# Mixture of experts: expert rows through a table in DRAM, gathered per token, instead of a product per item

**Profiler page.** How to read it: one execution, slowest core, us unless ns; L and a number is a source line. 1 busy time by engine, 2 the same in 40 slices (tenths; PEclk the granted TensorE clock), 3 DMA queues, 4 the chain that set the end, 5 groups by cost and what they waited for, 6 DMA issues and landing times.

```text
span 2095.3 us, 28841 instructions
## 1 busy us (share of the span) xinstructions
PE 2010.5 (96%) x12128; PEld 1113.1 (53%) x12128; DVE 659.9 (31%) x1436; ACT 379.0 (18%) x784; POOL 111.1 (5%) x94
## 2 busy tenths in 40 slices
PE   6999998999998999999989888999999999999998
PEld 5577775667774866777756544232323233333332
DVE  3255112345202474343549844010101010101112
ACT  3212103212102222243420012010101010101101
POOL 0000000000000000000006520000000000000000
PEclk9999999999999999999998988999999999999999
DMA  8245565334476222333322124889898989797973
GB/s 312 81 161 201 201 254 230 120 131 191 161 274 281 81 81 114 148 147 154 121 100 121 41 101 191 326 336 369 336 376 328 382 330 370 311 402 314 400 292 154
DMA packets 41645, 472.71 MB, mean 226 GB/s; under 512 B 4676, under 2 KB 6340, under 8 KB 8040
## 3 DMA queue, kind: packets, MB, share of 16 engines
q1 hardware_dynamic: 39008, 465.44, 55.8%
q10 hardware_dynamic: 2568, 6.31, 0.9%
HBM read 470.68 MB, written 1.06 MB: 225 GB/s over the span
## 4 chain that ended last, share of the span: by engine, by line
PE 88%; DVE 6%; DMA 4%; ACT 1%; issue 1%; ACTq 0%; SPq 0%; DVEq 0%
PE bank L896 20%; PE bank L549 14%; PE bank L926 11%; PE bank L848 7%; PE bank L860 3%; PE bank L712 3%; PE bank L541 3%; PE bank L534 3%; PE bank L718 3%; DMA arena<-in_wgu 2%; PE bank L562 2%; PE bank L976 2%; PE bank L968 2%; PE bank L1019 2%; PE bank L615 1%; PE bank L647 1%
## 5 line engine op out<-in xcount | busy, mean ns | idle before, releaser
L896 PE MATMUL bank<-arena 128*32 128x512 f32 x4096 | 452.2, 593 | 3.6 <-DMA arena<-in_wgu 3.4
L549 PE MATMUL bank<-arena 128*128 128x256 f32 x1408 | 315.7, 383 | 0.0
L896 PEld LDWEIGHTS bank<-arena 128*32 128x32 f32 x4096 | 130.4, 110 | 312.2 <-issue 296.1
L549 PEld LDWEIGHTS bank<-arena 128*128 128x128 f32 x1408 | 266.7, 192 | 54.5 <-issue 19.4
L926 PE MATMUL bank<-arena 128*32 128x512 f32 x2112 | 238.2, 595 | 0.0
L1992 DVE TENSOR_TENSOR arena<-arena,bank 128x256 f32<-128x256 f32 x64 | 26.9, 421 | 596.1 <-ACT arena L1405 541.2
L848 PE MATMUL bank<-arena 128*128 128x256 f32 x704 | 153.7, 379 | 0.1
L848 PEld LDWEIGHTS bank<-arena 128*128 128x128 f32 x704 | 133.6, 190 | 21.8 <-issue 4.1
L926 PEld LDWEIGHTS bank<-arena 128*32 128x32 f32 x2112 | 62.9, 109 | 133.3 <-issue 132.5
L1405 ACT ACTIVATE arena<-bank 128x256 f32<-128x256 f32 x64 | 24.5, 383 | 589.2 <-PE bank L896 589.2
L2206 POOL TENSOR_TENSOR arena<-arena 128x512 f32<-128x512 f32 x64 | 81.1, 1268 | 306.5 <-DVE arena L2039 304.0
(11 more groups left out here) (416 smaller groups left out, 1938.6 us busy)
## 6 DMA issues: line engine op xcount, KB each, us to landing
arena<-in_wgu SPq DMA_DIRECT2D x88, 2048.0 KB, 9.7
arena<-in_w SPq DMA_DIRECT2D x46, 2048.0 KB, 8.0
arena<-in_wdn SPq DMA_DIRECT2D x88, 1024.0 KB, 7.9
arena<-in_modw SPq DMA_DIRECT2D x24, 2048.0 KB, 10.0
arena<-in_wf SPq DMA_DIRECT2D x11, 3072.0 KB, 10.4
arena<-in_flt_deltas ACTq DMA_DIRECT2D x2, 1024.0 KB, 15.4
cst<-in_consts SPq DMA_DIRECT2D x1, 1162.0 KB, 16.6
arena<-in_x SPq DMA_DIRECT2D x1, 1024.0 KB, 5.3
```

What stands on the lines that cost most here:

```text
L549: ins = mm(bank[b][:, j * S:(j + 1) * S], w[:, col:col + P], hT[:, k, :], start=(k == 0), stop=(k == KT - 1))
L896: ins = mm(bank[w % 2][32 * j:32 * j + 32, :], hTe[:, k, TOK * b:TOK * b + TOK], wslot[c % RING][:, k, :], start=(k == 0), stop=(k == KT - ...
```

**Old kernel.**

- time, median of 3 (lowest to highest): 2093.66 us (2092.45 to 2097.27)
- the profiled execution: its time, its span: 2097.11 us, 2095.3 us
- TensorE busy, whole span: 2010.5 us (96%)
- chain that ended last, by engine: PE 88%, DVE 6%, DMA 4%, ACT 1%, issue 1%
- one item of the loop, 1590 to 1688 us: PE, DVE, ACT busy: 97.83, 11.78, 10.11 us of 98.00
- the same stretch: TensorE's granted clock, DMA busy share, GB/s: 1.00, 0.86, 352
- the last item, 1984.0 to 2082.4 us: DMA busy share, GB/s: 0.64, 255
- TensorE idle ahead of waves for gate and up weights, whole run: 3.4 us in 5 places, the longest 2.0 us

**Task.**

```python
def moe_swiglu(h, w_router, w_gate, w_up, w_down):
    logits = (h @ w_router).astype(jnp.float32)
    top_val, top_idx = lax.top_k(logits, TOP_K)
    weights = jax.nn.softmax(top_val, axis=-1)
    gates = jnp.sum(jax.nn.one_hot(top_idx, N_EXPERTS, dtype=jnp.float32) * weights[..., None], axis=-2)
    out = jnp.zeros_like(h)
    for e in range(N_EXPERTS):
        out = out + gates[..., e:e + 1] * swiglu(h, w_gate[e], w_up[e], w_down[e])
    return out
# in the block: x = x + gate * moe_swiglu(rmsnorm(x) * (1 + scale) + shift, ...); then the final rmsnorm
```

**Patch.** A table of 16 x 96 rows of 1024 f32 is laid in DRAM. Every item but the last adds the two halves of its third block (on VectorE) and writes its 96 rows to the table in three transfers, issued by ScalarE. The last item stands behind the loop as straight code; only in it are the one-hot matrix transposed and the rows returned by product. In the last item VectorE works out for each token the rows of its two experts and its gates (`token_rows`), GpSimd gathers the rows by four indirect transfers of 128 rows of 4 KB, and VectorE adds them into x (`rows_added`). An earlier transfer of 6 MB from one DRAM tensor to another fills the table during the dense feed-forward part. `gather` and its scaling are not run at the end of the last item.

```diff
@@ SyncE, behind the third load of the dense feed-forward weights
                     for i in range(2):
                         sp.dma_start(bst[i], a["b5"][:, i]).then_inc(sm["b5_landed"], 16)
+                    sp.dma_start(a["slots"].rearrange("i s d -> (i s d)").rearrange("(a b) -> a b", a=4 * P), a["w3"][0:3].rearrange("n p k -> (n p k)").rearrange("(a b) -> a b", a=4 * P))\
+                        .then_inc(sm["rows_out"], 16)
@@ TensorE
-            def expert(i):
+            def expert(i, final=False):
                 def lone():
-                    pe.wait_ge(sm["pt_ready"], i + 1)
...
                     if w == 0:
                         lone_sum()
-                        back(i)
                     else:
                         if w == 1:
-                            pe.wait_ge(sm["acc_out"], i + 2)
+                            pe.wait_ge(sm["ysb_ready"], i * 2 + 2)
                         turn(w - 1)
-                    if w == 1:
-                        turn_slots(i)
+                    if w == 1 and final:
+                        turn_slots()
...
                 turn(WAVES - 1)
-                gather(i + 1)
+                if not final:
+                    gather(i + 1)
...
-            with nc.Fori(0, items_of(pe), engines=[pe.engine], hint_back_edge=True) as i:
+            last = last_of(pe)
+            with nc.Fori(0, last, engines=[pe.engine], hint_back_edge=True) as i:
                 expert(i)
-            back(items_of(pe))
+            expert(last, True)
+            back(last)
@@ ScalarE
-            def expert(i):
+            def expert(i, final=False):
...
-                    if w == 1:
-                        act.wait_ge(sm["pt_ps"], i + 1)
+                    if w == 1 and final:
+                        act.wait_ge(sm["pt_ps"], 1)
                         F(ptb.rearrange("p a b -> p (a b)"), bank[3][:, :], ACT.Copy).then_inc(sm["pt_ready"], 1)
                 turned(WAVES - 1)
+                if not final:
+                    act.wait_ge(sm["ysb_ready"], i * 2 + 4)
+                    for rows, cols, src in ((slice(0, SLOTS), slice(0, 512), ysb[0:SLOTS, 0, :]),
+                                            (slice(0, 2 * TOK), slice(512, D), ysb[2 * TOK:P, 1, :]),
+                                            (slice(2 * TOK, SLOTS), slice(512, D), ysb[0:TOK, 1, :])):
+                        act.dma_start(a["slots"][i][rows, cols], src).then_inc(sm["rows_out"], 16)
@@ VectorE
-            def expert(i):
+            def expert(i, final=False):
                 for w in range(WAVES):
-                    if w == 3:
+                    if w == 3 and not final:
                         slots(i + 1)
+                    if w == 2 and final:
+                        token_rows(i)
+                    if w == WAVES - 2 and final:
+                        rows_added()
...
-                        taken_back(i)
-                link(v.tensor_copy(small[:, 46:48], pg.rearrange("p a b -> p (a b)")[:, bass.ds(i * 4 + 2, 2)]))
-                gathered(i + 1)
+                if not final:
+                    gathered(i + 1)
                 dve.wait_ge(sm["xdn_ps"], i * FFC + FFC)
+                dve.wait_ge(sm["rows_out"], i * (16 * 3) + 32)
                 for n in range(2):
-                    v.tensor_tensor(ysb[:, n, :], bank[4 + n][:, :], gateb[:, n * 512:(n + 1) * 512], ALU.mult)\
-                        .then_inc(sm["ysb_ready"], 1)
+                    gate = gateb[:, n * 512:(n + 1) * 512]
+                    ins = v.tensor_tensor(ysb[:, n, :], bank[4 + n][:, :], gate, ALU.mult)
+                    if not final:
+                        to, part = ((slice(2 * TOK, SLOTS), slice(SLOTS, P)), (slice(0, TOK), slice(TOK, 2 * TOK)))[n]
+                        link(ins)
+                        link(v.tensor_tensor(late[to, :], bank[4 + n][part, :], gate[part, :], ALU.mult))
+                        ins = v.tensor_tensor(ysb[to, n, :], ysb[to, n, :], late[to, :], ALU.add)
+                    ins.then_inc(sm["ysb_ready"], 1)
...
+            def token_rows(i):
...
+                dve.wait_ge(sm["rows_out"], i * (16 * 3) + 32)
+                for n, row in enumerate((one, row2)):
+                    link(v.tensor_scalar(row, row, 1.0, None, ALU.subtract))
+                    ins = v.tensor_copy(itab[:, ITEMS + 2 + 2 * n:ITEMS + 4 + 2 * n], row)
...
+                ins.then_inc(sm["row_of"], 1)
+
+            def rows_added():
+                dve.wait_ge(sm["rows_in"], 16 * 4)
+                for t in range(TT):
+                    for n, gate in enumerate((30, 36)):
+                        link(v.scalar_tensor_tensor(x[:, t, :], taken[:, n, t, :], small[:, gate + t:gate + t + 1], x[:, t, :],
+                                                    ALU.mult, ALU.add))
@@ GpSimd, at its end
+            pool.wait_ge(sm["row_of"], 1)
+            table = a["slots"].rearrange("i s d -> (i s) d")
+            for n in range(2):
+                for t in range(TT):
+                    at = ITEMS + 2 + 2 * n + t
+                    pool.indirect_dma_start(out=taken[:, n, t, :], out_offset=None, in_=table,
+                                            in_offset=bass.IndirectOffsetOnAxis(ap=itab[:, at:at + 1], axis=0))\
+                        .then_inc(sm["rows_in"], 16)
```

More of the change, by code:

```diff
@@ L192, in model @@
         small = sb("small", 96)
-        itab = ctx.enter_context(nc.sbuf_tensor("itab", [P, ITEMS + 2], mybir.dt.int32))
+        itab = ctx.enter_context(nc.sbuf_tensor("itab", [P, ITEMS + 6], mybir.dt.int32))
         def view(at, *shape):
@@ L311, in model @@
         pg = view(W + 9088, ITEMS, 4)
+        rowv = rk[:, 1, 0, 0:2, :]
+        rowm = rk[:, 1, 1, 0:2, :]
+        late = view(W + 3904, 512)
+        taken = view(W + 10752, 2, TT, D)
         uT = view(CH * 2, 8, S)
@@ L345, in model @@
                 fo_out lev_in lev_exp lev_ready lev_ps lev_used go_ps gn_ready gt_ps mix_ready
-                h_ps sil_ready hid_ready dn_ps acc_out b5_landed c5_landed s5_step s5_act c5_ready b5_ready b5_ps
+                h_ps sil_ready hid_ready dn_ps b5_landed c5_landed s5_step s5_act c5_ready b5_ready b5_ps
                 b5t_ready sv_used sv_ps cz_ready y_out sy_ps gelu_ready glu_ready tb_arg tb_ready iota_ready
-                w_ready z5_ready rt_ps rt_step rt_act items_ready oh_ready ga_ps hte_ready pt_ps pt_ready ysb_ready back_ps low_ready fin_landed stored absd_ready c_ready
+                w_ready z5_ready rt_ps rt_step rt_act items_ready oh_ready ga_ps hte_ready pt_ps pt_ready ysb_ready back_ps low_ready rows_out row_of rows_in stored absd_ready c_ready
                 x_part nstd_ready hta_ready ystd_ready ysq_ready dn_half
@@ L363, in items_of, with last_of @@
             return eng.value_load(itab[0:1, ITEMS:ITEMS + 1], min_val=EXPERTS, max_val=ITEMS - 1)
+        def last_of(eng):
+            return eng.value_load(itab[0:1, ITEMS + 1:ITEMS + 2], min_val=EXPERTS - 1, max_val=ITEMS - 2)
         @block.sync
@@ L450, in _ @@
             sp.wait_ge(sm["items_ready"], 1)
-            last = sp.value_load(itab[0:1, ITEMS + 1:ITEMS + 2], min_val=EXPERTS - 1, max_val=ITEMS - 2)
+            last = last_of(sp)
             with sp.Fori(0, last) as i:
@@ L960, in back @@
             def back(i):
-                pe.wait_ge(sm["hte_ready"], i + 1)
-                pe.wait_ge(sm["pt_ready"], i + 1)
+                pe.wait_ge(sm["pt_ready"], 1)
                 for t in range(TT):
@@ L966, in back @@
                         if t == 0:
-                            pe.wait_ge(sm["ysb_ready"], i * 2 + (n + 1))
+                            pe.wait_ge(sm["ysb_ready"], i * 2 + (n + 3))
                         mm(bank[6 - 2 * t + n][:, :], ptb[:, n, t * P:(t + 1) * P], ysb[:, n, :],
@@ L978, in gather, with turn_slots @@
                 ins.then_inc(sm["ga_ps"], 1)
-            def turn_slots(i):
-                pe.wait_ge(sm["hte_ready"], i + 1)
+            def turn_slots():
                 for n in range(2):
@@ L1463, in _ @@
                   bias=mods[:, 72 + k:73 + k]).then_inc(sm["hta_ready"], 1)
-            act.dma_start(finb, a["final"].partition_broadcast(P)).then_inc(sm["fin_landed"], 16)
+            act.dma_start(finb, a["final"].partition_broadcast(P)).then_inc(sm["rows_out"], 16)
             act.wait_ge(sm["items_ready"], 1)
-            with nc.Fori(0, items_of(act), engines=[act.engine], hint_back_edge=True) as i:
+            last = last_of(act)
+            with nc.Fori(0, last, engines=[act.engine], hint_back_edge=True) as i:
                 link.restart()
                 expert(i)
+            link.restart()
+            expert(last, True)
             F(small[0:1, 93:94], small[0:1, 95:96], ACT.Sqrt)
@@ L2063, in slots @@
                 if not isinstance(i, int):
-                    dve.wait_ge(sm["pt_ps"], i)
                     link(v.tensor_copy(small[:, 76:80], pg.rearrange("p a b -> p (a b)")[:, bass.ds(i * 4, 4)]))
```

(55 more changed lines are left out.)

**Effect.** The kernel needs nearly the same time, 0.42% less.

| | before | after |
|---|---|---|
| time, median of 13 runs (lowest to highest) | 2093.78 us (2092.45 to 2097.27) | 2085.24 us (2080.5 to 2092.11) |
| ratio, 95% interval | | 0.9958 [0.9949, 0.9967] |
| span of the profiled execution | 2095.3 us | 2078.7 us |
| expert loop, from the first lone job to the end of the last down product | 790.3 us | 774.5 us |
| TensorE idle ahead of the gate and up products | 3.4 us in 5 places | 15.4 us in 12 places |

The kernel is 8.5 us faster. 36.4 us of TensorE work had been taken off the chain. The profiled execution is one of the fastest of its kernel (2080.55 us); there the loop is 15.8 us shorter, so already in it 20.6 us of the 36.4 are missing. The runs of the changed kernel also lie further apart (11.6 us from the lowest to the highest, against 4.8 us).

The account below looks back on a forecast made before the run. The prediction took TensorE to bound the kernel in the expert loop. It took 36.4 us off the chain and gave 2 us back: 2093.66 - 36.4 + 2 = 2059 us, range 2050 to 2071 us.

Parts of the forecast that it names:

- 36.4 us of TensorE work: Expert loop and its end: `back` in eight items 29.0 us, `turn_slots` in seven 3.9 us, last gather 3.55 us come off.
- the chain: Expert loop: the chain of waits runs through TensorE, busy 97.83 of an item's 98.00 us, with `back` and `turn_slots` on it.
- beside the chain: Added work lies mostly off the chain: VectorE's half sums some 4 us against 1.29, needed some 15 us later.
- harmless at 1% of the traffic: Each item's store of 393 KB is about 1% of its traffic, in a stretch with 0.86 of DMA busy.
- The wait that would be given back: Chunk 4 lands at 1606.7 us, wave 2 would begin at 1606.6: slack used up, 0 to 1 us waiting per item.
- the code behind the loop: Leaving the loop for straight code may cost an instruction fetch like the present 1.49 us, which in turn may go.
- the 2 us given back: Total added back to the forecast time: waits for chunk 4 and a possible instruction fetch after the loop, 2 us in all.

**Why the prediction was right in direction and wrong in size.**

The forecast was 2059 us with a range of 2050 to 2071; the kernel took 2085.24 us, a gain of 8.5 us where 35 were forecast.

- Taking the back products off every item, `turn_slots` off seven and the last gather away was put at 36.4 us of TensorE work. Right: with the gate and up loads halved in both kernels, so that no weight is late, the change was worth 34.8 us (ratios 0.9818 and 0.9984).
- The work added on VectorE, GpSimd and ScalarE was put beside the chain. Nearly right. The rows were gathered in the last item at 1997 to 2002 us, landed in 7 to 13 us, and were added at 2034.41 us, without a wait of TensorE. ScalarE was late by 0.2 to 0.6 us in six items, 1.4 us in all.
- The stores into the table were taken as harmless at 1% of the traffic. They do not cause the waits for weights: with the stores left out these stayed (20.6 us in that trace). But without them the changed kernel took 2080.3 us, a ratio of 0.9921 against 0.9958 with intervals that do not touch, so they cost something, some 8 us by the medians.
- The wait that would be given back was looked for at the gate and up weights' chunk 4, issued at the end of wave 0 and needed at wave 2, and put at 0 to 1 us in each item, with the code behind the loop 2 us in all. Chunk 4 did behave so: 0.27, 0.55 and 0.66 us in three items. **The step that failed** is this term of the sum, the 2 us given back: chunk 4 was taken for the only load that the faster pace touches, and chunk 8, which wave 5 is the first to read, does not appear in the prediction. The time between chunk 8's issue and wave 5 did stay as it was (9.14 us in both traces), but the load, 9.0 to 9.3 us from issue to landing in most items before, took 11.0 to 12.0 us in most items after. The straight code of the last item cost one wait of 1.6 us, and the old one of 1.5 us behind the loop went, as was allowed for. The term "2 us in all" came to 20.6 us in the profiled execution and to 28 us by the medians.

The main cause of the outcome: the changed kernel's waves wait for gate and up chunk 8, 15.4 us of idle time ahead of the waves where it was 3.4, of which 13.6 us ahead of wave 5, and TensorE's clock falls to its lower level behind some of these waits, 5.0 us more. Issuing this one load ahead of two down loads took the changed kernel from a ratio of 0.9958 to 0.9849 (2063.84 us), and the kernel before only to 0.9993.

What makes the load late is in part the 0.53 us that `turn_slots` took between wave 1 and wave 2. Four idle transposes put back there made the changed kernel about 10 us faster (ratio 0.9912); three of four taken from the kernel before made it 13 us slower (1.006), with waits of 16.0 us. That is not all of it: with the transposes back, the changed kernel still lost about 14 of its 28 us, and whether the missing back products, the stores or something else takes these was not separated. The back products' 3.63 us ahead of wave 1 do not help by themselves: as much work put back there left the waits at 21.7 us (1.0092). My own first reason, that the back products' pause had let the DMA engines catch up behind chunk 4, fell with that run.

How a shorter time between the waves makes one DMA engine finish 2 to 3 us behind the others is not shown. In the traces the delay is there from the down weights' chunk 4 on, issued as wave 2 begins (5.5 us to landing before, 7.5 after in the item read). Without the transposes the issue of down chunk 4 and of gate and up chunk 7 comes earlier against the end of chunk 6's transfer; that the engines do or do not run empty there was argued and not measured by itself.

**What to carry to other kernels.**

When work is taken off an engine that a ring of loads feeds, list every load's issue, its landing and the moment it is needed, in order: slack of zero (9.14 us for a load of 9.3) is no wait today and the whole loss tomorrow, and it need not be the load next to the edit. Take the landing time as a spread over all items, not as the value of one: one item in eight of the kernel before already had the long 11.1 us. In a fixed issue order, a load with little slack should not stand behind one that waits for something later.

**What was not expected of the hardware.**

- The same 2 MB load in the same order took 9.0 to 9.3 us in most items of one kernel and 11.0 to 12.1 us in most of another, and something between in a few; where it took 11.4 us or more, the 1 MB loads just ahead of it took mostly 7.1 to 7.9 us instead of 4.7 to 5.1. The bulk arrives at much the same rate and one engine ends late.
- The kernel before got slower by 13 us from 3.2 us less of TensorE work (three of four transposes left out), and the changed one faster by about 10 us from 3.7 us more (four idle transposes).
- ScalarE loads a table twice in each item of both kernels, once for the copy of the lone job's sums. Before, that load ran early, while ScalarE had nothing else to do; in the changed loop it stands behind the stores, and so behind ScalarE's wait for the rows. The timeline before, up to an item's start:

```profile
1677.14 1.28 ACT L1400 ACT_TABLE_LOAD   x1
1689.80 0.60 ACT L1400 ACTIVATE arena<-bank 128x512 f32<-128x512 f32 x1 [11.38 <-PE bank L878]
```

and after:

```profile
1687.16 1.64 ACTq L1432 DMA_DIRECT2D slot_rows<-arena  x3
1689.34 1.28 ACT L1410 ACT_TABLE_LOAD   x1 [17.80 <-issue]
1690.63 0.60 ACT L1410 ACTIVATE arena<-bank 128x512 f32<-128x512 f32 x1
1691.25 1.28 ACT L1415 ACT_TABLE_LOAD   x1
```

The stores' issue and this table load, 2.9 us together, put the copy's end at the end of wave 0, which is where the 1.4 us of waits on ScalarE come from. With the stores left out the load runs early again (at 1672.47 us in that trace) and these waits are gone.
